# Reordering ScalarE and GpSimd in the retention loop, two convolution taps on VectorE, separate banks for the samples' items and staggered first loads in a hybrid decoder layer

**Profiler page.** The page is one execution under the profiler, slowest core; times in us unless marked ns, Lnnn a source line. Parts: engine busy times, 40 slices in busy tenths (PEclk is TensorE's granted clock), DMA queues, the critical chain, the costliest instruction groups (busy, mean ns, idle before and its releaser), DMA issues.

```text
span 888.4 us, 13739 instructions; the slowest of 8 cores (884.0 to 888.4 us)
## 1 busy us (share of the span) xinstructions
PE 815.2 (92%) x4936; PEld 427.8 (48%) x4936; DVE 365.3 (41%) x545; ACT 249.8 (28%) x469; POOL 216.6 (24%) x256
## 2 busy tenths in 40 slices
PE   2899977889889898979999999999999999999996
PEld 1754433444445444435555555555555544444443
DVE  2455435567676687864222212221222122222222
ACT  3577422343432434333111111111111111111111
POOL 3253324353554667542000000000000000000000
PEclk9999999999999999999999999999999999999999
DMA  9959707012111274211755546362222003323311
GB/s 207 229 143 195 156 1 122 25 66 77 61 72 49 79 143 138 93 71 66 167 71 72 80 63 87 57 95 31 42 41 32 1 1 119 119 95 119 118 60 60
DMA packets 23138, 78.25 MB, mean 88 GB/s; under 512 B 2640, under 2 KB 4432, under 8 KB 22304
## 3 DMA queue, kind: packets, MB, share of 16 engines
q0 software_dynamic: 7664, 27.92, 21.4%
q1 hardware_dynamic: 15120, 49.37, 16.3%
q10 hardware_dynamic: 288, 0.08, 0.0%
HBM read 85.68 MB, written 19.60 MB: 119 GB/s over the span
## 4 chain that ended last, share of the span: by engine, by line
PE 74%; ACT 6%; DVE 6%; issue 6%; POOL 5%; DMA 1%; DVEq 0%; ACTq 0%; POOLq 0%; SPq 0%
PE pb L884 18%; PE pb L840 18%; PE pb L844 18%; PE pb L635 6%; PE pb L644 5%; PE pb L751 4%; POOL sb_wd L464 2%; ACT sb_wd L1001 2%; DVE sb_wd L1062 1%; ACT sb_xs L952 1%; DMA sb_X<-xp 1%; POOL sb_ht L502 1%; POOL sb_wd L525 1%; ACT sb_wd L991 1%; PE pb L769 1%
## 5 line engine op out<-in xcount | busy, mean ns | idle before, releaser
L840 PE MATMUL pb<-sb_xt,sb_gu 128*128 128x422 bf16 (+1 forms) x880 | 176.8, 344 | 3.0 <-DVE sb_wd L1242 3.0
L844 PE MATMUL pb<-sb_xt,sb_gu 128*128 128x422 bf16 (+1 forms) x880 | 175.9, 343 | 0.0
L1250 DVE TENSOR_TENSOR sb_ht<-pb,sb_sgate 128x422 bf16<-128x422 f32 (+1 forms) x110 | 65.9, 599 | 249.6 <-PE pb L844 249.6
L884 PE MATMUL pb<-sb_wd,sb_ht 128*128 128x512 bf16 (+1 forms) x748 | 161.7, 379 | 0.0
L644 PE MATMUL pb<-sb_ht,sb_xt 128*128 128x512 bf16 (+2 forms) x560 | 130.5, 387 | 0.2 <-DVE sb_X L1191 0.2
L1009 ACT ACTIVATE sb_sgate<-pb 128x422 f32<-128x422 f32 (+1 forms) x110 | 57.6, 523 | 248.5 <-PE pb L840 248.4
L840 PEld LDWEIGHTS pb<-sb_xt,sb_gu 128*128 128x128 bf16 x880 | 85.6, 97 | 75.3 <-issue 4.1
L844 PEld LDWEIGHTS pb<-sb_xt,sb_gu 128*128 128x128 bf16 x880 | 85.7, 97 | 72.7 <-issue 0.8
L884 PEld LDWEIGHTS pb<-sb_wd,sb_ht 128*128 128x128 bf16 (+1 forms) x748 | 73.6, 99 | 87.9 <-issue 0.4
L635 PE MATMUL pb<-sb_xt,sb_wd 128*128 128x512 bf16 (+2 forms) x576 | 94.3, 324 | 12.8 <-DVE sb_ht L1140 7.0
L644 PEld LDWEIGHTS pb<-sb_ht,sb_xt 128*128 128x128 bf16 (+2 forms) x560 | 54.2, 100 | 61.4 <-issue 5.0
(11 more groups left out here) (107 smaller groups left out, 727.4 us busy)
## 6 DMA issues: line engine op xcount, KB each, us to landing
sb_X<-xp SPq DMA_DIRECT2D x32, 512.0 KB, 5.3
yp<-sb_X SPq DMA_DIRECT2D x32, 512.0 KB, 2.8
sb_gu<-gub POOLq DMA_DIRECT2D x22, 512.0 KB, 6.1
sb_X<-yp SPq DMA_DIRECT2D x16, 512.0 KB, 3.8
sb_wd<-wdb POOLq DMA_DIRECT2D x11, 512.0 KB, 9.3
sb_ht<-wretb POOLq DMA_DIRECT2D x4, 1024.0 KB, 23.2
sb_wd<-cwb POOLq DMA_DIRECT2D x3, 768.0 KB, 15.8
sb_wd<-srT SPq DMA_DIRECT2D x8, 256.0 KB, 3.0
```

The source lines that it names most:

```text
L840: ins = e.matmul(PB[bg][:, :c1 - c0], lhsT=GU[:, f % 3, kc, 0:128], rhs=XT[:, kc, 16 + c0:16 + c1], start=(kc == 0), stop=(kc == 7))
L844: ins = e.matmul(PB[bu][:, :c1 - c0], lhsT=GU[:, f % 3, kc, 128:256], rhs=XT[:, kc, 16 + c0:16 + c1], start=(kc == 0), stop=(kc == 7))
L884: ins = e.matmul(PB[bk][:n, :], lhsT=HT[:, f, mcol(t):mcol(t) + n], rhs=WD[:, f, cb * 512:(cb + 1) * 512], start=(f == 0), stop=(f == NFF ...
L1250: e.tensor_tensor(out=HT[:, f, c0:c1], in0=PB[gu_banks(k)[1]][:, :c1 - c0], in1=sgate[:, k % 2, :c1 - c0], op=ALU.mult).then_inc(S["dve_ht ...
```

**Starting point.**

| what | value |
|---|---|
| median of 3 runs | 891.5 us (890.78, 891.5, 932.12) |
| profiled execution, its own time | 890.23 us |
| span of its slowest core | 888.4 us |
| PE busy | 815.2 us (92%) |
| DVE, ACT, POOL busy | 365.3, 249.8, 216.6 us |

**Task.**

```python
xn = rmsnorm(x, norm1_g)
b_gate, c_gate, h, q, k, v, g = split(xn @ w_in)          # 3 x 512 and 4 x 512 columns
u = c_gate * h
ext = concatenate([conv_buf, u])
conv_out = b_gate * sum(w_conv[j] * ext[:, j:j + L] for j in range(3))
# retention, 8 heads of 64, chunks of 128 (a first one of 16)
scores = q k^T * decay;  intra = scores @ v;  cross = (q * q_decay) @ S
S = gamma^L * S + (k * k_decay)^T @ v
o = groupnorm(intra + cross) * ret_norm_g;  ret_out = silu(g) * o
x = x + concatenate([conv_out, ret_out]) @ w_out
x = x + (silu(rmsnorm(x) @ w_gate) * (rmsnorm(x) @ w_up)) @ w_down
y = rmsnorm(x)
```

**Patch.** Retention: on ScalarE the scaling of i-3 moves ahead of the square of i-1, the copy of q and k moves ahead of SiLU, and the state's copy moves behind it. On GpSimd the state's decay moves from directly behind the sum of k to behind the group norm's inverse root, and the inverse root for i-3 moves ahead of the sum of k. Convolution: `cmid`, its tap on ScalarE and the sum on GpSimd are gone; VectorE does the two older taps as two SCALAR_TENSOR_TENSOR. The samples' items take banks 6 and 7, three products side by side in one bank; the 20 others alternate between banks 0 to 2 and 3 to 5 among themselves, and one pair of items changes places. Start: x tile 3 waits for tile 2, weight blocks c and b are issued behind the second inverse root, the third whole block later, and three tables behind x tile 12 instead of 8.

```diff
+PROM = [k for k in range(NCONV) if k not in SAMP]
+def conv_place(k, br):
+    if k in SAMP:
+        j = SAMP.index(k)
+        return 6 + j % 2, 64 * br
+    return 3 * (PROM.index(k) % 2) + br, 0
+def conv_prev(k):
+    of = PROM if k in PROM else SAMP
+    i = of.index(k)
+    return of[i - 2] + 1 if i >= 2 else 0
...
# sync_prog
+                if t == 3:
+                    w.wait_ge("d_x2", 16)
                 load_x(t, x_rows(t), rows(t))
-                if t == 8:
+                if t == 12:
# pool_prog, start
+            load_cw0(2, "h")
...
+            rsqrt1(0)
+            rsqrt1(1)
+            load_cw0(1, "c")
+            load_cw0(0, "b")
+            rsqrt1(2)
+            load_cw(1)
+            rsqrt1(3)
+            rsqrt1(4)
+            load_cw(2)
...
+                if k == 1:
+                    load_cw(3)
# pool_prog, convolution
-                w.wait_ge("act_cacc", k + 1)
-                e.tensor_tensor(out=cacc[:, k % 2, :N], in0=cacc[:, k % 2, :N], in1=cmid[:, k % 2, :N],
-                                op=ALU.add).then_inc(S["pool_c1"], 1)
# pool_prog, retention
                 q_sum(i)
-                k_sum(i)
-                if i - 1 != SIDX:
-                    state_decay(i - 1)
                 if i >= 4:
                     rsqrt2(i - 3)
+                k_sum(i)
                 if i >= 2:
                     gate_centred(i - 1)
                     gn_rsqrt(i - 1)
+                if i - 1 != SIDX:
+                    state_decay(i - 1)
# pe_prog, convolution
-                w.wait_ge("act_hsb", k - 1)
+                w.wait_ge("dve_mix" if k in SAMP else "act_hsb", conv_prev(k))
                 conv_product(k, 2, "pe_h")
+                if k == 0:
+                    norm1_tr(3)
...
-                w.wait_ge("dve_u", k - 1)
+                w.wait_ge("dve_u", conv_prev(k))
                 conv_product(k, 1, "pe_c")
...
                 conv_product(k, 0, "pe_b")
                 if k == 0:
-                    norm1_tr(3)
                     norm1_tr(4)
# act_prog, retention
                 if i >= 4:
                     square2(i - 3)
+                    scale2(i - 3)
                 if i >= 2:
                     square_centred(i - 1)
-                if i - 1 != SIDX:
-                    state_copy(i - 1)
-                if i >= 4:
-                    scale2(i - 3)
-                w.wait_ge("pe_g", i)
-                w.wait_ge("dve_ro", i - 2)
-                e.activation(out=sg[:n, i % 2, :], in_=PB[3][:n, :], func=AF.Silu).then_inc(S["act_sg"], 1)
                 pq = pbf(4)
...
+                w.wait_ge("pe_g", i)
+                w.wait_ge("dve_ro", i - 2)
+                e.activation(out=sg[:n, i % 2, :], in_=PB[3][:n, :], func=AF.Silu).then_inc(S["act_sg"], 1)
+                if i - 1 != SIDX:
+                    state_copy(i - 1)
                 if i >= 2:
                     mixed_rows(i - 1)
# dve_prog: start, then convolution
             scale1(0)
+            columns1(0)
             scale1(1)
-            columns1(0)
+            columns1(1)
             scale1(2)
-            columns1(1)
+            columns1(2)
             scale1(3)
-            columns1(2)
-            scale1(4)
...
                 if k == 0:
                     columns1(3)
+                    scale1(4)
                     columns1(4)
...
+                e.scalar_tensor_tensor(out=acc, in0=ubuf[:, cc, off - 1:off - 1 + N] if k not in SAMP else ext[:, cc, :, 1:5],
+                                       scalar=wc[:, cc, 1:2], in1=acc, op0=ALU.mult, op1=ALU.add).then_inc(S["dve_c1"], 1)
+                w.wait_ge("dve_c1", k + 1)
+                e.scalar_tensor_tensor(out=acc, in0=ubuf[:, cc, off - 2:off - 2 + N] if k not in SAMP else ext[:, cc, :, 0:4],
+                                       scalar=wc[:, cc, 0:1], in1=acc, op0=ALU.mult, op1=ALU.add).then_inc(S["dve_c2"], 1)
```

**After the run.** The kernel now needs 4.3% less time.

The changed kernel took **853.5 us** (median of 4 runs, 852.98 to 854.41) against 892.3 for the kernel before on the same chip: ratio 0.957, 95% interval 0.955 to 0.959. Forecast: 850, range 838 to 867. The profiled execution took 853.89 us. In some executions part of the cores show a lower granted clock and the time is longer: the ratios leave out the longest of these and the medians leave out none, which moves no median here by more than 0.8 us, but on the second chip of the experiments at least two cores stood at 0.96 or less in every run of the kernel before, so that it took 897 us or more there while its other cores took 882 to 890 us as elsewhere.

The account below looks back on a forecast made before the run. TensorE's waits on other engines and low clock before 400 us were taken as the bound. Terms summed to 42.2 us, taken as 41 for overlap: 890.23 to 849 profiled, 850 us median, range 838 to 867.

Parts of the forecast that it names:

- start and 264 columns: Kernel start, 1 us gain (bounds -4 and 4), plus the 264-column convolution items, 1 us gain (bounds -2 and 2.8).
- last convolution items: Last convolution pairs go from 7.57 to 6.1 us as the stretch becomes TensorE's; 8 us gain, bounds 4 and 9.
- i = 1 to 3: Retention iterations 1 to 3: ScalarE's copy moves forward by 2.4, 1.1 and 1.9 us; 5.4 us gain.
- steady: Retention iterations 4 to 8: TensorE's 1.78 us wait for the copy goes, period 14.46 to 12.6 us; 9 us gain.
- i = 9, 10: Iteration 9's normed rows no longer held by GpSimd's sample-query mask, 4 us gain (bounds 0 and 5); iteration 10, 0.3 us.
- i = 11 to gate and up: Seven sample periods fall from 15.07 to 13.9 us, 8.2 us gain; the tail before gate and up gains 2.3 us.
- clock: Retention: fewer and shorter TensorE stops give back a third of the 8.9 us lost to the low clock level; 3 us.
- Rival A: Sample iterations and iteration 9: GpSimd goes from decay to mask without letting VectorE's normed rows in; 862 us, chance 0.13.
- Rivals B and E: B: VectorE bounds, 1 us more in 17 iterations, 867 us, 0.12. E: clock falls oftener, half the gain, 872 us, 0.06.
- the landing of tiles 3 and 4 may be 2 us later: Start: tile 3's load waits for tile 2's landing; set against up to 2 us gained from a scaling wait that goes.
- Rival C: Start: first items wait for weights or tiles 3 and 4, costing 4 us; 264-column items gain nothing; 856 us, chance 0.1.
- Rival D: Retention: ScalarE's scaling waits for a late root ahead of square and copy; 17 iterations 2 us longer, 906 us, chance 0.04.

**Why the prediction was right, and where it was not.**

Times are starts of one matmul group in the profiles of before (core 1) and after (core 0). The clock stands inside the measured gains, so its share (length x (1 - granted clock), as in the prediction) is taken out in the last column; as the granted clock is read to 0.01, each is good to some 0.3 us.

| stretch | forecast | measured | without clock |
|---|---|---|---|
| start and 264 columns | 2 | -2.5 | -1.0 |
| last convolution items | 8 | 9.5 | 7.7 |
| i = 1 to 3 | 5.4 | 3.6 | 3.9 |
| steady | 9 | 9.2 | 9.2 |
| i = 9, 10 | 4.3 | 3.8 | 1.6 |
| i = 11 to gate and up | 10.5 | 12.4 | 8.7 |
| clock | 3 | (inside) | 5.9 |
| gate, up, down | 0 | 0 | 0 |
| sum | 42.2 | 36.0 | 36.0 |

**Steady iterations: right**, in place, mechanism and size. L1203 and the decay behaved as taken from the earlier trace rows. Rival A fell: L1203 takes 0.89 us, ends 0.56 behind the decay, and was held only in iteration 10 (2.17 us), where no decay stands ahead of the mask. In iteration 9 it fell narrowly: L1203 was issued 0.30 us ahead of the mask, and with the taps undone, where it came 0.08 us behind the mask's start, it was held for 4.52 us. The Trainium skill, page "SBUF — State Buffer", section "Who interferes with whom", says that a VectorE instruction with two SBUF inputs contends with a GpSimd instruction that reads SBUF. The trace agrees, since in all three cases L1203 ended 0.55 or 0.56 us behind the GpSimd instruction that had started first. The new taps, of which the prediction said that they could be held, were not: with 512 columns they took 0.745 and 0.752 us on average, the one tap of before 0.752.

**Rivals B and E** fell: in the steady iterations TensorE waits neither for rotary products nor for residuals, and the granted clock is 0.96 to 1.00 in the stretches of retention, some 0.99 over all of it.

**The start: wrong, and on the bad side.** The step that failed is "the landing of tiles 3 and 4 may be 2 us later", a term of the sum that was mis-sized and put against a gain of the same size. On cores 0, 2, 4 and 6 tile 3's square started 3.7 to 4.4 us later than in before and tile 4's 6 to 8.6 us later, since the queue ran empty. TensorE paid for it inside the first item, on core 0 with 3.50 us ahead of the product with c:

```profile
22.32 1.01 PE L650 MATMUL pb<-sb_ident,sb_xs 128*128 128x128 bf16 x8 [3.50 <-DVE sb_xs L1067]
```

The clock took another 1.5 us (0.90 for 0.94). The bound of -4 held the term. Rival C named tiles 3 and 4 without the empty queue, and about its loss came, though its sign didn't, as the first item started at 16.90. With the wait removed the slowest core is 3.1 us ahead of before's (49.4 for 52.5), where the two terms had said 2. The other four cores were at most 2.6 us later with tile 4 and two of them started the 512-column items 4 us earlier; the metric takes the slowest.

**Iterations 1 to 3: the term was mis-sized**, 3.6 for 5.4, and the third is the one that failed. Counted from projection q of the first, the first iteration won 2.3 us up to its scores (2.4 forecast), the second 1.0 (1.1) and the third 0.4 (1.9). In the first two TensorE still stops for the copy, 1.35 and 1.46 us, since it can't run ahead of the transposes and no output projection covers it. Of the third:

```profile
157.77 0.58 PE L760 MATMUL pb<-sb_ident,sb_wd 128*128 128x128 bf16 x4 [0.72 <-DVE sb_wd L1180]
...
170.62 0.41 PE L741 MATMUL pb<-sb_wd 64*128 64x128 bf16 x8 [1.19 <-ACT sb_wd L1001]
```

```profile
146.31 0.41 PE L766 MATMUL pb<-sb_wd 64*128 64x128 bf16 x8 [1.46 <-ACT sb_wd L1018]
148.19 0.38 PE L785 MATMUL pb<-sb_ident,sb_wd 128*128 128x128 bf16 x4 [1.47 <-DVE sb_wd L1203]
```

The wait for the copy there was 1.19 us in before, so 1.9 couldn't be had. It went, but the turned rows (L785) now wait 1.47 us for the normed rows instead of 0.72, and the low level behind that stop costs 0.3 us more.

**Iteration 9: the mechanism was right, the end of GpSimd's mask was mis-sized.** L1203 took 0.88 us instead of 4.23. From its start to the matmuls that read the masks it was 8.60 us in before (257.41 to 266.01), forecast 4.2, measured 6.1:

```profile
236.87 0.88 DVE L1203 TENSOR_TENSOR sb_wd<-sb_wd,sb_gst 128x512 bf16<-128x512 f32 x1 [2.03 <-POOL sb_gst L561]
...
240.67 2.09 DVE L1258 TENSOR_TENSOR sb_gu<-sb_wd,sb_sgate 128x2048 bf16<-128x2048 bf16 x1
```

```profile
237.17 4.51 POOL L603 TENSOR_TENSOR sb_ht<-sb_wd,sb_sgate 128x2048 bf16<-128x2048 bf16 x1
```

```profile
243.01 1.17 PE L715 MATMUL pb<-sb_gu 128*64 128x64 bf16 x32 [2.27 <-DVE sb_gu L1258]
```

VectorE's mask ended 1.1 us behind GpSimd's, as I said, but that one starts behind the decay and ended 4.8 us behind L1203's start, where I had put 3.0.

**Sample iterations: right in period** (13.8 for 13.9), in cause (the key mask; TensorE waits 0.71 to 0.97 us where I said about 1). The tail ahead of gate and up gave 0.5 us, not 2.3: from the last scores to the first gate product it is 5.88 us for 6.35.

**The clock: right in direction, too small**, 5.6 us in retention for 3; the last convolution items won another 1.8, and the start lost 1.5. Without the clock the stretches gave 30.1 us where 39.2 were forecast (42.2 less the 3 for the clock): the start is 3.0 short, i = 1 to 3 1.5, i = 9 and 10 2.7, i = 11 to gate and up 1.8, and the other two even out to 0.1. The clock hides 2.9 of these 9.1 us. So 850 is near 853.5 in part by luck, because errors cancel.

**Rival D** did not happen. The kernel with GpSimd's order undone (892.8 us) shows its first half, a scaling that waits for a late root and holds the square and the copy; but there the ring closes over the square sums and the normed rows, and not over scores and values.

**What to carry to other kernels.**

A wait that one queue was relieved of must be followed through the other: each of the two reorderings alone is slower than neither (892.8 and 950.0 us against 887.0), because the instruction moved on one engine waits for the one moved on the other. Staggering the first loads helps only while something else keeps the queue filled; look at the DMA share in slices of half a microsecond and at the first products of all cores, not of one. After each gain read what is late next: the key mask, tile 4 and the wait for tile 3 were plain in the profile after, and gave 14.5 us more.

**What was not expected of the hardware.**

One load that waited for the landing of another left all 16 DMA engines of core 0 with next to no work for 1.6 us (busy share 0.01) and made the cores unequal: tile 3's square started at 14.9 to 20.1 us by core (14.3 to 16.3 in before), the first 512-column product between 46.6 and 55.0 us, where before it was 50.1 to 52.5.

Equal stops of TensorE don't always bring the low level: behind a stop of 1.95 us for the copy a sample iteration of the kernel before took 15.04 us, behind one of 1.92 us the next took 16.58. None of the stops of 0.71 to 0.97 us in the sample iterations of after was followed by it.

Which of two engines comes first can hang on a few tenths of a microsecond in a stage that nobody edited. With the convolution taps undone, the normed rows of iteration 9 came 0.37 us later behind their root than in after, fell behind the start of GpSimd's mask, and took 4.52 us instead of 0.88.
